# Two norms of a two-block transformer kernel: three of four tile pairs added to x by accumulating transfers

## The chip, the cores and the metric

The kernel runs on one core of a Trainium2 chip. The metric is device time in microseconds (us), lower is better. The core has TensorE (PE: matmuls), VectorE (DVE), ScalarE (ACT), GpSimd (POOL) and SyncE (SP), which work from separate instruction streams and meet at semaphores. SP, ACT and POOL can also issue transfers (DMAs), which 16 DMA engines carry out.

## The reference

Two transformer blocks follow each other on 512 tokens of width 1024, in fp32. The part that matters here is the end of the first block's mixer, its feed-forward layer and the entry of the second block:

```python
def rms_norm(x, g):
    xf = x.astype(jnp.float32)
    y = xf * lax.rsqrt(jnp.mean(xf * xf, axis=-1, keepdims=True) + EPS)
    return (y * g.astype(jnp.float32)).astype(x.dtype)

def first_block(x, ...):
    h = rms_norm(x, attn_pre_norm)
    h = hybrid_mixer(h, ...)
    x = x + rms_norm(h, attn_post_norm)       # double norm 1: this norm ...
    h = rms_norm(x, ffn_pre_norm)             # ... and this one, back to back
    h = conv_ffn(h, ...)
    x = x + rms_norm(h, ffn_post_norm)        # double norm 2: this one ...
    return x

def second_block(x, meta_tokens, ...):
    h = concatenate([meta_tokens, x])          # 16 more tokens, 528 in all
    h = h + 0.5 * swiglu(rmsnorm(h, ffn1_norm), ...)   # ... and this one
```

So there are two places where a branch is normed, added to x, and x is normed again before the next matrix product.

## The kernel before

Activations lie transposed: xT is eight tiles of 128 features by 512 tokens (528 in the second block), k = 0 to 7. Every fp32 product is made of three matmuls in a reduced format: each operand is split into an upper half (ScalarE: h_hi, w_hi) and a lower half, the rest (VectorE: h_lo, w_lo). For each tile k, TensorE does h_hi with w_hi, h_lo with w_hi and h_hi with w_lo. It can begin tile k when `h_lo_done` counts h_lo of that tile.

At a double norm the order is this:

1. TensorE sums the squares of the branch over the features (`sum_tokens`, L2602), ScalarE takes a root and VectorE its reciprocal, and TensorE spreads the result over a PSUM bank (`spread`, L2609).
2. VectorE multiplies the branch (y_merge in norm 1, y_ffn in norm 2) by that bank (L1605; L1954 for single tiles) and adds it to xT (L1610; L1958 for single tiles). Each addition raises the semaphore `x_new`.
3. ScalarE makes h_hi of the new xT (`h_upper`, L841), which is xT times a gain, then the squares for the second norm (`squares`, L857). The first four tiles' squares go to two buffers in tmp and are summed by TensorE (L2629); the others go to late_sq and are summed later.
4. VectorE makes h_lo (`h_lower`, L1565), and TensorE starts the next product on two output tiles at once (`two_units`, L2650): tile k for both, then tile k+1 for both. The second norm's factor is applied to the outputs afterwards, so the product needn't wait for it.

Before step 4 TensorE fills the wait for VectorE and ScalarE with matmuls whose result nobody reads (`keep_busy`, L2616): one ahead of `spread`, and then five in norm 1 or three in norm 2.

The order of each engine is that in which the code is written, without a scheduler. `add_normed` is VectorE's order for both norms: it handles pairs of tiles, and in each round it multiplies the next pair, makes h_lo of the pair before, and then adds. Norm 2 takes tiles 0 and 1 singly (L1952 to L1958) and calls `add_normed` with first=2. POOL's stream issues a transfer of x into xT, one of constants, sets `power`, and then waits for the windows of the second block's feed-forward layer (`ffn2_sums`), where it issues accumulating transfers from the weights in HBM (L782, L785).

Of the kernel before, what the change touches and what calls it, by code (L numbers as in the profile page):

```python
# [10 lines left out]
ALU = mybir.AluOpType  # L11
# [3 lines left out]
P = 128  # L15
DM = 1024
KT = DM // P
SEQ = 512
META = 16
T1, T2 = SEQ, SEQ + META  # L20
# [96 lines left out]
def program(nc, x_d, meta_d, stream_d, params_d, const1_d, const2_d, bias_lhs_d, bias_rhs_d, scratch, out_d):  # L117
    ctx = ExitStack()
    with ctx:
        def alloc(stack, name, shape, dt=F32):  # L120
            return stack.enter_context(nc.sbuf_tensor(name, shape, dt))

        def sem(name):
            return ctx.enter_context(nc.semaphore(name))


        xT = alloc(ctx, "xT", [P, KT, T2])
# [39 lines left out]
        def par(name):  # L167
            a, n = PARAMS[name]
            return params[:, a:a + n]
# [24 lines left out]
        with ExitStack() as s:  # L194
# [5 lines left out]
            with ExitStack() as t:  # L200
                y_merge = alloc(t, "y_merge", [P, KT, SEQ])
# [19 lines left out]
        with ExitStack() as s:  # L221
            y_ffn = alloc(s, "y_ffn", [P, KT, SEQ])
# [52 lines left out]
        ps = ctx.enter_context(nc.psum_tensor("ps", [P, 8, 512], F32))  # L275
# [7 lines left out]
        gain_in, small_in, second_in = sem("gain_in"), sem("small_in"), sem("second_in")  # L283
        x_in = [sem(f"x_in{k}") for k in range(KT)]
        first_in = sem("first_in")
        bias_in, bias_ps, bias_vec_done = sem("bias_in"), sem("bias_ps"), sem("bias_vec_done")
        bias_out, bias_ready = sem("bias_out"), sem("bias_ready")
        lam_dot, lam_exp = sem("lam_dot"), sem("lam_exp")
        zeroed = sem("zeroed")
        sumsq_done, stat_ps, std_done = sem("sumsq_done"), sem("stat_ps"), sem("std_done")  # L290
        inverse_done, spread_done = sem("inverse_done"), sem("spread_done")
        x_new, h_hi_done, h_lo_done = sem("x_new"), sem("h_hi_done"), sem("h_lo_done")
# [52 lines left out]
        def at(i):  # L345

            return slice(i, i + 1) if isinstance(i, int) else bass.ds(i, 1)

        def tile(t, i, n):

            return t[:, at(i), 0:n].rearrange("p a n -> p (a n)")
# [13 lines left out]
        def spreads(r):  # L365

            return {1: 1, 3: 2}.get(r, 3)
# [58 lines left out]
        def blocks1(n):  # L426

            kind, _, b = units1[n]
            return 2 if kind == "D" else min(b + 1, 2)
# [13 lines left out]
        def neg_max1(n):  # L443

            kind, _, b = units1[n]
            return {"A": a_neg[:, b, :], "D": od_r[:, b, :, HD + 1], "B": stat[:, 8 + 4 * (n % 2):12 + 4 * (n % 2)]}[kind]

        def row_sum1(n, k):

            kind, _, b = units1[n]  # L450
            i = 16 + 4 * (n % 2) + k
            return {"A": a_sum[:, b, k:k + 1], "D": od_r[:, b, k, HD:HD + 1], "B": stat[:, i:i + 1]}[kind]
# [63 lines left out]
        def ffn2_base(which, L):  # L516

            return (U_B2 // 2 + RING_LAYER // 2 * L + which * (RING_FF2 + N_MIX + KT) // 2,
                    G_B2 // 2 + GROUPS_LAYER // 2 * L + which * (GROUPS_FF2 + KT) // 2,
                    FF1_TILES + FF2_TILES * (2 * L + which))  # L520
# [216 lines left out]
        def _(pool):  # L737
# [31 lines left out]

            pool.memset(power[:, :], -0.5)  # L770

            def inverse_root(out, mean_square, done):
                nc.gpsimd.tensor_scalar(out, mean_square, EPS, None, ALU.add)
                pool.drain()
                nc.gpsimd.tensor_tensor(out, out, power[0:out.shape[0], 0:out.shape[1]], ALU.pow).then_inc(done, 1)
# [23 lines left out]
            for L in range(LAYERS):  # L799
                ffn2_sums(0, L)  # L800
                pool.wait_ge(small_in, 16)
                pool.drain()
                inverse_root(warm[:, 0:1], eps, carried)
                for k in (0, 1, "m", 2, 3):
                    if k == "m" and L == LAYERS - 1:
                        continue
                    if k == "m":
                        pool.wait_ge(odm_read, L + 1)
                        inverse_root(m_small[:, 2, 0:4], m_small[:, 2, 4:8], m_rstd_done)
                    else:  # L810
                        pool.wait_ge(od_read, ND * L + 4 * k + 4)
                        inverse_root(d_rstd[:, k % 2, :], d_ssq[:, k % 2, :], d_rstd_done)
                for h in range(RET_HEADS):
                    pool.wait_ge(bn_done, 4 * L + h + 1)
                    inverse_root(r_rstd[:, h % 2, :], mv[:, h % 2, :, 1], r_rstd_done)
                ffn2_sums(1, L)
# [3 lines left out]
        def _(act):  # L820
# [18 lines left out]
            def h_upper(q, k, gain_at, n):  # L839

                nc.scalar.activation(h_hi[:, at(k), 0:n].rearrange("p a n -> p (a n)"), tile(xT, k, n), ACT.Identity,  # L841
                                     scale=par("gain")[:, at(gain_at * KT + k)]
                                     ).then_inc(h_hi_done, 1)

            def h_upper_pair(q, k, gain_at, n):

                for i in range(2):
                    h_upper(q, k + i, gain_at, n)
                squares(q, k, n)

            def squares(q, k, n):

                for i in range(2):
                    if k < EARLY_SQ:
                        wait(act, sq_read, EARLY_SQ * (q - 1) + k + i - 1)
                    square = tmp[:, 2 + i, 0:n] if k < EARLY_SQ else late_sq[:, k + i - EARLY_SQ, 0:n]
                    nc.scalar.activation(square, xT[:, k + i, 0:n], ACT.Square).then_inc(sq_tile, 1)  # L857

            def third_hi_first(half, n):
                act.wait_ge(w_arrived[0], 16 * half + 16)  # L860
                act.wait_ge(half_read, n)
                nc.scalar.activation(w_hi[:, 0, 0:BLK], w_raw[:, 0, 0:BLK], ACT.Copy).then_inc(hi_ahead, 1)
# [181 lines left out]
            for k in range(0, KT, 2):  # L1044
                if k == KT - 2:
                    third_hi_first(U_FF1 // 2 + 1, 1)
                act.wait_ge(x_new, k // 2 + 1)
                h_upper_pair(1, k, 2, T1)
            third_hi_rest(U_FF1 // 2 + 1)
            split_hi(*following(U_FF1 // 2, 1))  # L1050
# [76 lines left out]
            for k in range(0, KT, 2):  # L1127
                if k == KT - 2:
                    third_hi_first(ffn2_base(0, 0)[0] + 1, 2)
                for i in range(2):  # L1130
                    act.wait_ge(x_new, KT // 2 + (k + i + 1 if k == 0 else k // 2 + 2))
                    h_upper(2, k + i, 4, T2)
                squares(2, k, T2)
            third_hi_rest(ffn2_base(0, 0)[0] + 1)
# [400 lines left out]
        def _(dve):  # L1535
            V = nc.vector
# [25 lines left out]
            def h_lower(q, k, gain_at, n):  # L1562

                dve.wait_ge(h_hi_done, KT * q + k + 1)
                V.scalar_tensor_tensor(h_lo[:, at(k), 0:n].rearrange("p a n -> p (a n)"), tile(xT, k, n),  # L1565
                                       par("gain")[:, at(gain_at * KT + k)],
                                       h_hi[:, at(k), 0:n].rearrange("p a n -> p (a n)").bitcast(F32),
                                       ALU.mult, ALU.subtract).then_inc(h_lo_done, 1)
# [27 lines left out]
                dve.drain()  # L1596
                V.tensor_tensor(sumsq[:, 0:n], sumsq[:, 0:n], tmp[:, 3, 0:n], ALU.add).then_inc(sumsq_done, 1)

            def add_normed(y, q, gain_at, n, first=0):

                dve.wait_ge(spread_done, spreads(2 * q - 1))
                r = ps[:, 4:5, :].broadcast_to([P, 2, SEQ])
                for k in range(first, KT + 2, 2):
                    if k < KT:
                        V.tensor_tensor(y[:, k:k + 2, :], y[:, k:k + 2, :], r, ALU.mult)  # L1605
                    for i in range(first // 2 if k == first else 0, 2 if k else 0):
                        h_lower(q, k - 2 + i, gain_at, n)
                    dve.drain()
                    if k < KT:
                        V.tensor_tensor(xT[:, k:k + 2, 0:SEQ], xT[:, k:k + 2, 0:SEQ], y[:, k:k + 2, :], ALU.add  # L1610
                                        ).then_inc(x_new, 1)


            V.memset(std[:, :], 0.0).then_inc(zeroed, 1)
# [214 lines left out]
            token_inverse(1)  # L1829
            dve.wait_ge(slot_free[1], G_OUT1 // 2 + KT // 2)  # L1830
            dve.wait_ge(second_in, 32)
            add_normed(y_merge, 1, 2, T1)
            V.memset(u_pad[:, :, 0:2], 0.0)
            third_lo_first(1)
            late_squares(1, T1)
# [5 lines left out]
            for part in range(2):  # L1841
# [72 lines left out]
                with dve.Fori(0, KT // 2) as i:  # L1914
                    for s in range(2):
# [3 lines left out]
                        y = tile(y_ffn, m, SEQ)  # L1919
# [32 lines left out]
            dve.wait_ge(spread_done, spreads(3))  # L1952
            for k in range(2):
                V.tensor_tensor(y_ffn[:, k, :], y_ffn[:, k, :], ps[:, 4, :], ALU.mult)  # L1954
                if k:
                    h_lower(2, 0, 4, T2)
                dve.drain()
                V.tensor_tensor(xT[:, k, 0:SEQ], xT[:, k, 0:SEQ], y_ffn[:, k, :], ALU.add).then_inc(x_new, 1)  # L1958
            add_normed(y_ffn, 2, 4, T2, first=2)
            dve.wait_ge(second_in, 32)  # L1960
            third_lo_first(2)
            late_squares(2, T2)
# [1593 lines left out]
```

## Time and profile before

| what | value |
|---|---|
| median of 3 runs | 3046.74 us (3046.45 to 3046.88) |
| profiled execution, time / span | 3046.71 us / 3045.0 us |
| TensorE busy | 3025.1 us, 99% of the span |
| VectorE busy | 2122.1 us, 70% |
| ScalarE busy | 1451.9 us, 48% |
| GpSimd busy | 191.5 us, 6% |
| TensorE's mean granted clock | 0.998 of full |

The span is the stretch from the first to the last instruction. A timeline row gives start, duration, engine, line, operation, what it writes from what it reads, its shape, how many equal ones are merged (x2), and in brackets how long the engine stood idle before it and what ended that. Merged rows cover the stretch from the first start to the last end. The ends of matmuls are modelled, so starts are the better thing to compare. Norm 1 lies at 500 to 526 us, norm 2 at 1048 to 1075 us.

### The profile page before, as it was taken

To read this page: it belongs to the slowest core of one execution; us is meant where nothing else is said; L and a number is where in the kernel's file an instruction comes from. 1 tells how busy PE (TensorE), PEld (TensorE's weight loads), DVE (VectorE), ACT (ScalarE), POOL (GpSimd) and SP (SyncE) were. 2 spreads that over 40 slices of the span, in tenths; PEclk is the share of its full clock that TensorE was granted. 3 is DMA by queue.
4 is the path that set the end of the run, shared out by engine and by line. 5 is a ranking of instruction groups with operands and counts; after the bars stand their busy time and mean duration, and the time that the engine had idled before them with its cause. 6 is when DMAs were issued, how large, how long until landed. Compare 5 with 4: busy or idle time off the path is not lost.

```text
span 3045.0 us, 55707 instructions
## 1 busy us (share of the span) xinstructions
PE 3025.1 (99%) x20552; PEld 2762.7 (91%) x20552; DVE 2122.1 (70%) x3137; ACT 1451.9 (48%) x2554; POOL 191.5 (6%) x237
## 2 busy tenths in 40 slices
PE   9999999999999999999999999999999999999998
PEld 7778887888888799999999999999999999989998
DVE  5545645773576488877667788868887776788876
ACT  4454424442343265634752455535554465355542
POOL 1000000000000011100000011001110000001100
PEclk9999999999999999999999999999999999999999
DMA  4111222222222266533111476335653321247633
GB/s 161 63 63 63 104 97 98 91 96 97 97 90 97 83 162 181 144 119 104 63 63 63 128 188 177 113 111 167 176 158 111 105 70 63 70 144 191 172 111 119
DMA packets 131033, 347.94 MB, mean 114 GB/s; under 512 B 14798, under 2 KB 16334, under 8 KB 130752
## 3 DMA queue, kind: packets, MB, share of 16 engines
q1 hardware_dynamic: 103536, 292.34, 27.9%
q0 software_dynamic: 27056, 53.16, 10.0%
q8 instruction: 107, 1.75, 0.2%
q14 instruction: 46, 0.38, 0.0%
q10 hardware_dynamic: 288, 0.31, 0.0%
HBM read 343.58 MB, written 2.17 MB: 114 GB/s over the span
## 4 chain that ended last, share of the span: by engine, by line
PE 80%; issue 16%; DVE 2%; ACT 1%; POOL 1%; DVEq 0%; POOLq 0%; DMA 0%; ACTq 0%; SPq 0%
PE ps L2586 26%; PE ps L2706 10%; PE ps L2978 9%; PE ps L2975 8%; PE ps L2976 8%; PE ps L3044 6%; PE ps L3333 3%; PE ps L2723 1%; PE ps L3026 1%; PE ps L3027 1%; PE ps L3028 1%; PE ps L2791 1%; PE ps L3111 1%; PE ps L2650 1%; PE ps L2779 0%
## 5 line engine op out<-in xcount | busy, mean ns | idle before, releaser
L825 ACT ACTIVATE w_hi<-w_raw 128x1024 fp32r<-128x1024 f32 (+1 forms) x326 | 341.7, 1048 | 582.1 <-PE ps L2586 266.8
L1541 DVE TENSOR_TENSOR w_lo<-w_raw,w_hi 128x1024 fp32r<-128x1024 f32 (+1 forms) x334 | 404.0, 1210 | 208.2 <-ACT w_hi L825 201.9
L2586 PE MATMUL ps<-h_hi,w_hi 128*128 128x512 f32 (+1 forms) x832 | 274.6, 358 | 0.3
L2586 PE MATMUL ps<-h_lo,w_hi 128*128 128x512 f32 (+1 forms) x832 | 273.8, 357 | 0.0
L2586 PE MATMUL ps<-h_hi,w_lo 128*128 128x512 f32 (+1 forms) x832 | 272.6, 356 | 0.0
L3111 PE MATMUL ps<-h_hi,w_hi 128*128 128x264 f32 (+1 forms) x864 | 253.8, 294 | 1.2 <-DVE mix L2298 1.1
L3111 PE MATMUL ps<-h_hi,w_lo 128*128 128x264 f32 (+1 forms) x864 | 245.1, 284 | 0.0
L3111 PE MATMUL ps<-h_lo,w_hi 128*128 128x264 f32 (+1 forms) x864 | 244.7, 283 | 0.0
L1182 ACT ACTIVATE h_spare<-ps 128x264 f32<-128x264 f32 (+1 forms) x304 | 118.3, 389 | 136.6 <-PE ps L2978 136.5
L3111 PEld LDWEIGHTS ps<-h_hi,w_hi 128*128 128x128 f32 x864 | 162.6, 188 | 12.0 <-issue 7.9
L2978 PE MATMUL ps<-t_hi,w_lo 128*128 128x264 f32 (+1 forms) x608 | 173.2, 285 | 0.0
L2975 PE MATMUL ps<-t_hi,wx_hi 128*128 128x264 f32 (+1 forms) x608 | 171.9, 283 | 1.2 <-DVE wx_lo L2002 1.2
L2978 PE MATMUL ps<-h_hi,w_lo 128*128 128x264 f32 (+1 forms) x608 | 173.1, 285 | 0.0
L2976 PE MATMUL ps<-t_lo,w_hi 128*128 128x264 f32 (+1 forms) x608 | 172.6, 284 | 0.0
L2975 PE MATMUL ps<-h_hi,w_hi 128*128 128x264 f32 (+1 forms) x608 | 172.5, 284 | 0.0
L2975 PE MATMUL ps<-t_hi,w_hi 128*128 128x264 f32 (+1 forms) x608 | 172.2, 283 | 0.0
L2978 PE MATMUL ps<-t_hi,wx_lo 128*128 128x264 f32 (+1 forms) x608 | 172.1, 283 | 0.0
L2586 PEld LDWEIGHTS ps<-h_hi,w_hi 128*128 128x128 f32 x832 | 147.3, 188 | 27.1 <-DVE w_lo L1541 1.0
L2976 PE MATMUL ps<-h_lo,w_hi 128*128 128x264 f32 (+1 forms) x608 | 171.9, 283 | 0.0
L2976 PE MATMUL ps<-t_lo,wx_hi 128*128 128x264 f32 (+1 forms) x608 | 171.5, 282 | 0.0
L2586 PE MATMUL ps<-f_lo,w_hi 128*128 128x512 f32 (+1 forms) x564 | 171.5, 342 | 0.0
L2586 PE MATMUL ps<-f_hi,w_hi 128*128 128x512 f32 (+1 forms) x564 | 171.1, 341 | 0.0
(477 smaller groups left out, 8708.0 us busy)
## 6 DMA issues: line engine op xcount, KB each, us to landing
w_raw<-in_stream SPq DMA_DIRECT2D x384, 512.0 KB, 3.3
s_raw<-in_stream SPq DMA_DIRECT2D x152, 256.0 KB, 4.3
s_raw<-in_stream POOLq DMA_DIRECT2D x152, 256.0 KB, 3.8
tmp<-in_stream SPq DMA_DIRECT2D x76, 256.0 KB, 4.8
w_raw<-in_stream SPq DMA_DIRECT2D x32, 256.0 KB, 2.6
w_mix<-in_stream SPq DMA_DIRECT2D x24, 256.0 KB, 3.4
w_mix<-in_stream SPq DMA_DIRECT2D x12, 512.0 KB, 4.6
w_mix<-in_stream POOLq DMA_DIRECT2D x24, 256.0 KB, 4.7
```

The source lines that it names most:

```text
L825: nc.scalar.activation(w_hi[:, s, 0:n], w_raw[:, s, 0:n], ACT.Copy).then_inc(hi_done, 1)
L1182: nc.scalar.activation(copies[:, slot, :], ps[:, bank_no, 0:hn], ACT.Copy, scale=scale).then_inc(copied, 1)
L1541: V.tensor_tensor(w_lo[:, s, 0:n], w_raw[:, s, 0:n], w_hi[:, s, 0:n].bitcast(F32), ALU.subtract).then_inc(lo_done, 1)
L2586: last = T.matmul(out[:, p, :], w[:, s, j * P:(j + 1) * P], x[:, k, c0:c1], start=start and j == 0 and r == 0, stop=stop and j == len(ks) ...
L2650: last = T.matmul(outs[u][:, p, :], w[:, u, k * P:(k + 1) * P], x[:, k, c0:c1], start=k == 0 and t == 0, stop=k == KT - 1 and t == 2)
L2706: last = T.matmul(out, w[:, s, k * P:(k + 1) * P], x[:, k, 0:SEQ], start=k == 0 and r == 0, stop=k == KT - 1 and r == 2)
L2975: T.matmul(ps[:, out, 0:hn], w_up[:, c], x_up[:, k0 + j, cols], start=start and j == 0, stop=False, skip_group_check=shared)
L2976: T.matmul(ps[:, out, 0:hn], w_up[:, c], x_low[:, k0 + j, cols], start=False, stop=False, skip_group_check=shared)
L2978: last = T.matmul(ps[:, out, 0:hn], w_low[:, c], x_up[:, k0 + j, cols], start=False, stop=stop and j == KH - 1, skip_group_check=shared)
L3044: last = T.matmul(ps[:, number[name], 0:hn], w[:, d % 2, c], x[:, k, cols], start=name not in begun, stop=ends and r == 2 and D_CLOSE[p][n ...
L3111: last = T.matmul(out, w[:, s, k * P:(k + 1) * P], x[:, k, cols], start=k == 0 and r == 0, stop=k == KT - 1 and r == 2)
L3333: last = T.matmul(bank((6, 0)[s], n_out)[:, p, :], w[:, s, k * P:(k + 1) * P], x[:, k % 4, c0:c1], start=first and k == ks[0] and r == 0, ...
```

## The change

Tiles 0 and 1 are still multiplied and added by VectorE. For the pairs (2,3), (4,5) and (6,7), VectorE only multiplies; it does the three multiplications one after the other and raises `x_new` after each. POOL waits for each and issues a transfer that adds the pair of y, in SBUF, to the pair of xT, in SBUF (512 KB each). Each pair's transfer has a semaphore of its own, three that earlier loads used (`small_in`, `bias_in`, `second_in`), and ScalarE waits for that one in place of `x_new`. VectorE makes all eight h_lo after the three multiplications.

```diff
+        pair_in = {2: (small_in, 16), 4: (bias_in, 32), 6: (second_in, 32)}
...
             pool.memset(power[:, :], -0.5)
+
+            def branch_add(y, norm):
+                for k in range(2, KT, 2):
+                    pool.wait_ge(x_new, (1, 6)[norm] + k // 2)
+                    pool.dma_start(xT[:, k:k + 2, 0:SEQ], y[:, k:k + 2, :], accum_op=ALU.add).then_inc(pair_in[k][0], 16)
+
+            branch_add(y_merge, 0)
+            branch_add(y_ffn, 1)
...
-                act.wait_ge(x_new, k // 2 + 1)
+                if k == 0:
+                    act.wait_ge(x_new, 1)
+                else:
+                    act.wait_ge(pair_in[k][0], pair_in[k][1] + 16)
                 h_upper_pair(1, k, 2, T1)
...
                 for i in range(2):
-                    act.wait_ge(x_new, KT // 2 + (k + i + 1 if k == 0 else k // 2 + 2))
+                    if k == 0:
+                        act.wait_ge(x_new, 5 + i)
+                    else:
+                        act.wait_ge(pair_in[k][0], pair_in[k][1] + 32)
                     h_upper(2, k + i, 4, T2)
...
-            def add_normed(y, q, gain_at, n, first=0):
-
-                dve.wait_ge(spread_done, spreads(2 * q - 1))
+            def scaled_pairs(y):
+
                 r = ps[:, 4:5, :].broadcast_to([P, 2, SEQ])
-                for k in range(first, KT + 2, 2):
-                    if k < KT:
-                        V.tensor_tensor(y[:, k:k + 2, :], y[:, k:k + 2, :], r, ALU.mult)
-                    for i in range(first // 2 if k == first else 0, 2 if k else 0):
-                        h_lower(q, k - 2 + i, gain_at, n)
-                    dve.drain()
-                    if k < KT:
-                        V.tensor_tensor(xT[:, k:k + 2, 0:SEQ], xT[:, k:k + 2, 0:SEQ], y[:, k:k + 2, :], ALU.add
-                                        ).then_inc(x_new, 1)
+                for k in range(2, KT, 2):
+                    V.tensor_tensor(y[:, k:k + 2, :], y[:, k:k + 2, :], r, ALU.mult).then_inc(x_new, 1)
+
+            def first_normed(y):
+
+                dve.wait_ge(spread_done, spreads(1))
+                V.tensor_tensor(y[:, 0:2, :], y[:, 0:2, :], ps[:, 4:5, :].broadcast_to([P, 2, SEQ]), ALU.mult)
+                dve.drain()
+                V.tensor_tensor(xT[:, 0:2, 0:SEQ], xT[:, 0:2, 0:SEQ], y[:, 0:2, :], ALU.add).then_inc(x_new, 1)
+                scaled_pairs(y)
...
-            add_normed(y_merge, 1, 2, T1)
+            first_normed(y_merge)
+            for k in range(KT):
+                h_lower(1, k, 2, T1)
...
             for k in range(2):
                 V.tensor_tensor(y_ffn[:, k, :], y_ffn[:, k, :], ps[:, 4, :], ALU.mult)
-                if k:
-                    h_lower(2, 0, 4, T2)
                 dve.drain()
                 V.tensor_tensor(xT[:, k, 0:SEQ], xT[:, k, 0:SEQ], y_ffn[:, k, :], ALU.add).then_inc(x_new, 1)
-            add_normed(y_ffn, 2, 4, T2, first=2)
+            scaled_pairs(y_ffn)
+            for k in range(KT):
+                h_lower(2, k, 4, T2)
```

VectorE's instructions at norm 1 before, from the first multiplication of y_merge on:

```order
L1605 TENSOR_TENSOR y_merge<-y_merge,ps 128x1024
L1610 TENSOR_TENSOR xT<-xT,y_merge 128x2x512
L1605 TENSOR_TENSOR y_merge<-y_merge,ps 128x1024
L1565 SCALAR_TENSOR_TENSOR h_lo<-xT,params,h_hi 128x512 x2
L1610 TENSOR_TENSOR xT<-xT,y_merge 128x2x512
L1605 TENSOR_TENSOR y_merge<-y_merge,ps 128x1024
L1565 SCALAR_TENSOR_TENSOR h_lo<-xT,params,h_hi 128x512 x2
L1610 TENSOR_TENSOR xT<-xT,y_merge 128x2x512
```

And the same place in the changed kernel, whose lines have other numbers (L1623 and L1618 multiply, L1625 adds, L1580 makes h_lo):

```order
L1623 TENSOR_TENSOR y_merge<-y_merge,ps 128x1024
L1625 TENSOR_TENSOR xT<-xT,y_merge 128x2x512
L1618 TENSOR_TENSOR y_merge<-y_merge,ps 128x1024 x3
L1580 SCALAR_TENSOR_TENSOR h_lo<-xT,params,h_hi 128x512 x8
L1850 MEMSET u_pad 128x2x2
L1588 TENSOR_TENSOR w_lo<-w_raw,w_hi 128x512
```

One multiplication stood between the first addition and the first h_lo; now three do. Three additions are gone from VectorE.

VectorE at norm 2 before, where the first two tiles are single:

```order
L1954 TENSOR_TENSOR y_ffn<-y_ffn,ps 128x512
L1958 TENSOR_TENSOR xT<-xT,y_ffn 128x512
L1954 TENSOR_TENSOR y_ffn<-y_ffn,ps 128x512
L1565 SCALAR_TENSOR_TENSOR h_lo<-xT,params,h_hi 128x528
L1958 TENSOR_TENSOR xT<-xT,y_ffn 128x512
L1605 TENSOR_TENSOR y_ffn<-y_ffn,ps 128x1024
L1565 SCALAR_TENSOR_TENSOR h_lo<-xT,params,h_hi 128x528
```

And in the changed kernel:

```order
L1971 TENSOR_TENSOR y_ffn<-y_ffn,ps 128x512
L1973 TENSOR_TENSOR xT<-xT,y_ffn 128x512
L1971 TENSOR_TENSOR y_ffn<-y_ffn,ps 128x512
L1973 TENSOR_TENSOR xT<-xT,y_ffn 128x512
L1618 TENSOR_TENSOR y_ffn<-y_ffn,ps 128x1024 x3
L1580 SCALAR_TENSOR_TENSOR h_lo<-xT,params,h_hi 128x528 x8
```

The first h_lo stood ahead of the second addition; now the second addition and three double multiplications stand ahead of it.

## Rows read from the trace of the kernel before

**Rows 1.** The page's busy times: engine, us, share of the span, instructions.
```profile
PE 3025.1 (99%) x20552; PEld 2762.7 (91%) x20552; DVE 2122.1 (70%) x3137; ACT 1451.9 (48%) x2554; POOL 191.5 (6%) x237
```

**Rows 2.** Timeline of norm 1: start, us, engine, line, operation.
```profile
506.21 5.31 PE L2616 MATMUL ps<-params 128*128 128x512 f32 x10
506.55 1.22 DVE L1605 TENSOR_TENSOR y_merge<-y_merge,ps 128x1024 f32<-128x1024 f32 x1 [2.21 <-PE ps L2609]
507.85 1.23 DVE L1610 TENSOR_TENSOR xT<-xT,y_merge 128x1024 f32<-128x1024 f32 x1
508.99 1.22 DVE L1605 TENSOR_TENSOR y_merge<-y_merge,ps 128x1024 f32<-128x1024 f32 x1
509.11 1.33 ACT L841 ACTIVATE h_hi<-xT,params 128x512 fp32r<-128x512 f32 x2 [5.50 <-DVE xT L1610]
...
510.12 1.41 DVE L1565 SCALAR_TENSOR_TENSOR h_lo<-xT,params,h_hi 128x512 fp32r<-128x512 f32 x2
...
511.02 0.73 PE L2650 MATMUL ps<-h_hi,w_hi 128*128 128x512 f32 x1
...
512.75 1.02 PE L2629 MATMUL ps<-tmp,params 128*128 128x512 f32 x2
...
514.99 1.02 PE L2629 MATMUL ps<-tmp,params 128*128 128x512 f32 x2
...
525.92 0.39 PE L2586 MATMUL ps<-h_hi,w_hi 128*128 128x512 f32 x1
```

**Rows 3.** Timeline of norm 2, same columns.
```profile
1055.09 3.92 PE L2616 MATMUL ps<-params 128*128 128x512 f32 x6
...
1056.19 0.69 DVE L1958 TENSOR_TENSOR xT<-xT,y_ffn 128x512 f32<-128x512 f32 x1
...
1056.80 0.68 DVE L1954 TENSOR_TENSOR y_ffn<-y_ffn,ps 128x512 f32<-128x512 f32 x1
...
1057.75 0.77 DVE L1565 SCALAR_TENSOR_TENSOR h_lo<-xT,params,h_hi 128x528 fp32r<-128x528 f32 x1 [0.27 <-ACT h_hi L841]
...
1058.66 0.59 PE L2650 MATMUL ps<-h_hi,w_hi 128*128 128x264 f32 x2
...
1060.75 1.13 PE L2629 MATMUL ps<-tmp,params 128*128 128x264 f32 x4 [0.30 <-ACT tmp L857]
...
1063.18 1.05 PE L2629 MATMUL ps<-tmp,params 128*128 128x264 f32 x4
...
1065.87 1.06 PE L2629 MATMUL ps<-tmp,params 128*128 128x264 f32 x4
...
1068.21 1.05 PE L2629 MATMUL ps<-tmp,params 128*128 128x264 f32 x4
```

**Rows 4.** The page on transfers: queue, packets, MB, share; issues, KB, us to landing.
```profile
q0 software_dynamic: 27056, 53.16, 10.0%
...
w_raw<-in_stream SPq DMA_DIRECT2D x384, 512.0 KB, 3.3
s_raw<-in_stream POOLq DMA_DIRECT2D x152, 256.0 KB, 3.8
```

**Rows 5.** Stretches: us, TensorE busy (x), granted clock, DMA share, GB/s.
```profile
501.00:502.00 1.00, 0.00 (x0) 1.00 0.42 168
...
504.00:505.00 1.00, 0.88 (x4) 0.75 0.00 0
...
507.00:508.00 1.00, 1.00 (x3) 0.55 0.13 49
...
1048.00:1049.00 1.00, 0.00 (x0) 1.00 0.00 0
...
1050.00:1051.00 1.00, 0.81 (x6) 0.81 0.00 0
...
1057.00:1058.00 1.00, 1.00 (x4) 0.77 0.00 0
...
511.00:526.00 15.00, 15.00 (x59) 1.00 0.00 0
1059.00:1075.00 16.00, 15.64 (x114) 1.00 0.00 1
```

## The prediction

> **What bounds the kernel now.** I read the page's busy times first: TensorE is busy for 3025.1 of 3045.0 us [rows 1], so only what makes TensorE wait or run slower can move the time, and work taken off VectorE gains nothing by itself. Then I read the timelines of the two norms, the only places that the change touches [rows 2, 3]. The reader is to see what TensorE waits for there.
>
> In norm 1 the fillers run up to the first real matmul (their modelled end lies past its start, so I take 511.0), the first h_lo starts at 510.12, and the first real matmul starts at 511.02 [rows 2]. From there TensorE is busy for 15.00 of 15.00 us [rows 5]. Its rhythm says the same: squares and the tile behind them take 2.24 us (512.75 to 514.99), and the last three tiles, which have no squares ahead, (525.92 - 512.75 - 4 x 2.24) / 3 = 1.40 each, so squares cost 0.84 [rows 2]. VectorE's pairwise order feeds it just in time, and no wait remains that a faster feed could remove.
>
> In norm 2 the first matmul is at 1058.66, after the first h_lo (1057.75, 0.77 long) [rows 3]. Here there are small waits. The undisturbed step is 1068.21 - 1065.87 = 2.34 us. Tile 1 took 1063.18 - 1060.75 = 2.43 and tile 2 took 1065.87 - 1063.18 = 2.69, which is 0.09 and 0.35 too much. Tile 0 took 1060.75 - 1058.66 = 2.09, and the row behind it names 0.30 of that as a wait for ScalarE's squares [rows 3]. Together 0.74 us is to be won in norm 2, and nothing in norm 1.
>
> **The change part by part: when TensorE starts.** TensorE's first tile needs the first h_lo. In norm 1 one multiplication stood between the first addition and that h_lo; now three stand there. One takes 510.12 - 508.99 = 1.13 us from start to start, so the first h_lo starts at 508.99 + 3 x 1.13 = 512.38 rather than 510.12: +2.26 us [rows 2]. TensorE follows 0.90 us after its start, as before: 513.28. The fillers are as many as before and cover nothing of it, since they end at about 511.0.
>
> In norm 2 the second addition, too, moves ahead of the first h_lo. The second multiplication starts at 1056.80 and takes 0.68; an addition follows its multiplication by that time plus 0.08 (507.85 - 506.55 - 1.22), so at 1057.56. The next instruction starts 0.61 after an addition (1056.80 - 1056.19), at 1058.17. Three multiplications later it is 1061.56, against 1057.75 before: +3.81 us [rows 2, 3]. TensorE starts at 1062.47.
>
> **What the late start gives back.** With the other h_lo bunched behind the first one, and the squares of tiles 0 and 1 made long before, the waits of 0.74 us in norm 2 go. Net 3.81 - 0.74 = +3.07 there and +2.26 in norm 1, 5.33 us for both. Queued behind the three multiplications on VectorE are the eight h_lo and then the lower half of the next weights and the sum of the late squares. TensorE, which uses these, is 2.3 or 3.8 us later itself, and it never stood idle for them in 511 to 526 [rows 5], so they stay hidden.
>
> **The transfers.** Each adds 512 KB: 128 partitions times two rows of 2 KB, 256 packets, 16 for each DMA engine. The trace shows no accumulation from SBUF. It shows 256 KB accumulated from HBM on the same queue in 3.8 us from issue to landing. A packet there costs 10.0% of 3045 x 16 us over 27056, or 0.18 us, for about 2 KB [rows 4]. So 256 KB are 8 packets for each DMA engine, 1.4 of the 3.8 us, and 512 KB take 3.8 + 1.4 = 5.2 us. That is the nearest row, and I take it. Below stands the plain load of 512 KB with 3.3 us [rows 4]; above I double everything, 10.4 us. The DMA engines are otherwise idle in both norms (share 0.00) [rows 5].
>
> The second pair's multiplication ends at 508.99 + 1.22 = 510.21 in norm 1. Its transfer lands at about 515.5; ScalarE takes 0.7 for h_hi (two took 1.33) and VectorE 0.75 for h_lo (two took 1.41), so that tile 2 is ready at 517.0. TensorE wants it at 513.28 + 1.73 (tile 0) + 2.24 (tile 1) + 0.84 (squares) = 518.1 [rows 2]. That leaves 1.1 us. In norm 2: 1058.17 + 1.22 = 1059.39, landed 1064.6, ready 1066.2, wanted at 1062.47 + 1.79 (tile 0 without its wait) + 2.34 + 0.84 = 1067.4: 1.2 us [rows 3]. The later pairs land every 2.9 us (16 packets), while TensorE spends 4.5 us on a pair and only falls further behind them. So at 5.2 us the transfers cost nothing; at 3.3 us they cost nothing either.
>
> A rule of the Trainium skill speaks against the change: "SBUF — State Buffer", section "SBUF: two separate sides", says in its box on the "DVE blocks DMA" trap that GpSimd can't write a transfer's descriptors while VectorE holds the port pair that the two share in a two-port mode. By the same page ("Who interferes with whom") an instruction with one SBUF input outside those modes doesn't contend, and these multiplications read y in SBUF and the factor in PSUM; no row here shows the two side by side. What it would cost if it applied stands under rival 3, worked out from rows.
>
> **The clock.** The granted clock fell twice near these places. TensorE was idle from 501 on, and the clock fell in 504 to 505 (mean 0.75, so at about 504.5) and was back in 507 to 508 (0.55: at 507.9), 3.4 us. It was idle from before 1048.0, and the clock fell at about 1050.6 (0.81) and was back at about 1057.5 (0.77), 6.8 us [rows 5]. These are the levels 1.2 and 2.4 GHz: matmuls take twice as long. A fall came 2.6 to 3.5 us after the start of the idle time.
>
> The change adds two idle stretches ahead of dense work: about 511.0 to 513.3 (2.3 us) and 1058.6 to 1062.5 (3.9 us). The second is longer than either of these. By the same lag the clock falls at 1061.2 to 1062.1 and is back after 3.4 to 6.8 us, at 1064.6 to 1068.9. That overlaps real matmuls by 2.1 to 6.4 us, of which half is lost: 1.1 to 3.2, and I take 2.1. The first stretch is shorter and lies between fillers and dense matmuls; the fall at 504.5 had an idle stretch followed only by small matmuls and gaps. I leave it out and price it at 1.7 us (half of 3.4) as a rival.
>
> "TensorE: Matmul & The Clock Gate" in the Trainium skill, Part 1, says that the low clock is the default and activity releases it; the rows agree with it (low after idle, full again after fillers).
>
> **Sum.** 2.26 + 3.07 + 2.1 = 7.4 us on the profiled execution's 3046.71 us, which stands at the median of the runs (3046.74): 3054.1 us.
>
> **Rivals.**
> 1. No fall of the clock: 3046.7 + 5.3 = 3052.0. For it: the fillers right before the gap; the waits of 0.3 to 0.5 us inside norm 2 left the clock at 1.00 [rows 5]. Against: 3.9 us is longer than the idle time seen before either fall. Chance 0.22.
> 2. The clock falls in both norms: 7.4 + 1.7, so 3055.8. For it: 2.3 us is close to the idle time before 1050.6. Chance 0.17.
> 3. The transfers are slow and take TensorE's place as the bound. From 6.3 us to landing they decide. At 10.4 us with 5.7 us between pairs the second pair's tile is 4.1 us late in each norm, and the last pair's another 2 x (5.7 - 4.5) = 2.4: up to 6.5 a norm, 13 in all. A middle value, 8 us with packets as in the rows, costs 1.7 a norm: with the late starts and 1 us for the clock (a slower TensorE waits less), 3046.7 + 5.3 + 3.4 + 1 = 3056.4; the full one is 3065. The same middle value comes out if VectorE's multiplications hold up the issue: the first transfer is then issued 2 x 1.13 us later and tile 2 is 1.2 us late in each norm, 3055.4 with the clock's 1 us. For it: a source in SBUF is new here. Against it: the issues of before took their 3.8 us with VectorE 70% busy [rows 1, 4]. Chance 0.15, of which 0.03 for the held issue.
> 4. Not slower. One mechanism: TensorE's stretch of 511 to 526 is paced by VectorE after all, as matmul ends are modelled, and the late start is regained because the eight h_lo now stand in a row, 0.71 us each (1.41 for two), where a pair of tiles took VectorE 2 x 1.23 + 1.41 = 3.9 us. It gives back 2.26 and 3.07, so 3046.7, and it decides only if 2.24 us a tile is VectorE's pace. Against it: VectorE's pair takes 3.9 us, TensorE's 4.48, and the last tiles run at 1.40 each [rows 2]. Chance 0.04.
>
> **How the numbers follow.** The forecast has 0.42. The measurement can tell about 0.2% of this kernel, 6.1 us, from no change. Rival 1 (5.3) falls below it, rival 4 too, and the low end of the forecast (5.3 + 1.1 = 6.4) is close to it, so "same" gets 0.28, "faster" 0.01, "slower" 0.71. The range goes from 3050.8 (rival 1 with a little less than its sum) to 3059.5 (rival 3 at its middle and somewhat more), which leaves out rival 4 and the slow end of rival 3.
>
> **What would show it.** In the changed profile: TensorE's first matmul of `two_units` 2.3 and 3.8 us later behind its fillers; a new wait of TensorE for h_lo of about 2.2 and 3.9 us; transfers of 512 KB that land in about 5.2 us; no wait for tiles 2, 4 and 6; a stretch at half clock from about 1062 on. The prediction is wrong if the first h_lo doesn't stand behind three multiplications, if a transfer takes more than 6.3 us, or if the clock stays full (then by 2 us).

## The result, and the profile after

| kernel | median, us | lowest to highest | ratio to before, 95% interval |
|---|---|---|---|
| before | 3046.43 (11 runs) | 3044.36 to 3046.88 | |
| changed | 3053.12 (11 runs) | 3049.89 to 3055.16 | 1.0024 [1.0016, 1.0031] |

The change makes the kernel slower: the median is 6.7 us higher (0.22%; the ratio in the table, 1.0024, is an estimate over all runs), and the interval lies clear of 1. The forecast was 3054.1, in a range of 3050.8 to 3059.5. The profiled execution took 3052.12 us, 5.4 more than that of before.

VectorE and TensorE at norm 1 of the changed kernel (columns as in [rows 2]):

```profile
506.49 1.22 DVE L1623 TENSOR_TENSOR y_merge<-y_merge,ps 128x1024 f32<-128x1024 f32 x1 [2.22 <-PE ps L2626]
...
508.93 3.48 DVE L1618 TENSOR_TENSOR y_merge<-y_merge,ps 128x1024 f32<-128x1024 f32 x3
512.32 1.41 DVE L1580 SCALAR_TENSOR_TENSOR h_lo<-xT,params,h_hi 128x512 fp32r<-128x512 f32 x2
516.40 1.41 DVE L1580 SCALAR_TENSOR_TENSOR h_lo<-xT,params,h_hi 128x512 fp32r<-128x512 f32 x2 [2.68 <-ACT h_hi L850]
```

```profile
506.15 5.29 PE L2633 MATMUL ps<-params 128*128 128x512 f32 x10
513.21 0.47 PE L2667 MATMUL ps<-h_hi,w_hi 128*128 128x512 f32 x1 [1.77 <-DVE h_lo L1580]
...
514.67 1.02 PE L2646 MATMUL ps<-tmp,params 128*128 128x512 f32 x2
...
516.92 1.02 PE L2646 MATMUL ps<-tmp,params 128*128 128x512 f32 x2
...
527.86 0.39 PE L2603 MATMUL ps<-h_hi,w_hi 128*128 128x512 f32 x1
```

The three multiplications stand where one stood in [rows 2], and TensorE has a new wait of 1.77 us for the first h_lo. It doesn't wait for tile 2: the first of the two h_lo from 516.40 is there at about 517.1, and TensorE, after the squares at 516.92, comes to tile 2 at about 517.8.

Norm 2 of the changed kernel, as in [rows 3]:

```profile
1057.18 0.69 DVE L1973 TENSOR_TENSOR xT<-xT,y_ffn 128x512 f32<-128x512 f32 x1
...
1059.15 3.48 DVE L1618 TENSOR_TENSOR y_ffn<-y_ffn,ps 128x1024 f32<-128x1024 f32 x3
1062.54 1.44 DVE L1580 SCALAR_TENSOR_TENSOR h_lo<-xT,params,h_hi 128x528 fp32r<-128x528 f32 x2
1066.60 1.45 DVE L1580 SCALAR_TENSOR_TENSOR h_lo<-xT,params,h_hi 128x528 fp32r<-128x528 f32 x2 [2.62 <-ACT h_hi L850]
```

```profile
1063.45 0.48 PE L2667 MATMUL ps<-h_hi,w_hi 128*128 128x264 f32 x2 [3.99 <-DVE h_lo L1580]
...
1080.40 0.41 PE L2603 MATMUL ps<-h_hi,w_hi 128*128 128x264 f32 x2
```

TensorE's first matmul comes 6.27 us after the first addition's start (1063.45 - 1057.18), where it was 2.47 (1058.66 - 1056.19) [rows 3]: 3.80 later, behind a wait of 3.99.

The granted clock around it, answering to [rows 5] (columns as there; 1.00 is 2.4 GHz, 0.50 is 1.2 GHz, and a value between them is a stretch that holds both):

```profile
1054.00:1055.00 1.00, 1.00 (x4) 0.50 0.26 33
1057.00:1058.00 1.00, 1.00 (x3) 0.82 0.00 0
...
1063.00:1064.00 1.00, 0.55 (x4) 1.00 1.13 197
1064.00:1065.00 1.00, 1.00 (x8) 0.60 1.10 178
1066.00:1067.00 1.00, 1.00 (x4) 0.50 1.08 184
1067.00:1068.00 1.00, 1.00 (x7) 0.70 1.07 190
```

One stretch at 1.2 GHz, of 3.4 us in place of 6.8, lies at 1054 to 1057.4 under the small matmuls and fillers. A new one lies at 1064.2 to 1067.6, under real matmuls.

Transfers, first the page's queue row, then the two groups of the new transfers, and then the times from issue to landing, of norm 1 and of norm 2:

```profile
q0 software_dynamic: 28688, 56.31, 10.9%
```

```profile
L776 POOL DMA_DIRECT2D xT<-y_merge x3: 1241/1361/1457, 510.4 to 512.7; - x3
L776 POOL DMA_DIRECT2D xT<-y_ffn x3: 1197/1282/1382, 1060.7 to 1062.9; - x3
...
DMA to landing us min/median/max: 5.2/6.9/8.4
...
DMA to landing us min/median/max: 5.1/8.2/9.7
```

The queue has 3.15 MB more than in [rows 4], six times 512 KB. The first of each three lands after 5.2 and 5.1 us; the others queue behind it.

**Where the time went.** Three marks in each norm divide it: TensorE's sum over tokens, VectorE's first multiplication, TensorE's first real matmul, and its first matmul after the double unit. For the profiled executions, in us:

| | before, norm 1 | changed | before, norm 2 | changed |
|---|---|---|---|---|
| sum to first multiplication | 4.29 | 4.31 | 5.24 | 4.10 |
| multiplication to first real matmul | 4.47 | 6.72 | 3.23 | 7.04 |
| first real matmul to the next unit | 14.90 | 14.65 | 16.29 | 16.95 |

The middle row holds the cost of the order, +2.25 and +3.81. The sums of the columns differ by 2.02 and 3.33, 5.35 of the 5.4 us between the profiled executions. The first row carries the clock: how much of a low stretch hits the matmuls ahead of the multiplication. The last row carries the low stretch under real matmuls and, against it, the small waits that are gone. Nothing was changed between the sum and norm 2's first multiplication, and still that stretch took anything from 3.0 to 5.6 us in the profiles of this document. So the 1.14 us that it is shorter here are nothing to count on.

The marks not shown so far are these, of the kernel before: the sums over tokens of both norms, and norm 2's first multiplication and next unit.

```profile
502.26 1.05 PE L2602 MATMUL ps<-params,norm_work 128*128 128x1 f32 x8 [1.49 <-DVE norm_work L1827]
...
1050.19 1.49 PE L2602 MATMUL ps<-params,norm_work 128*128 128x1 f32 x8 [2.44 <-DVE norm_work L1586]
...
1055.43 0.69 DVE L1954 TENSOR_TENSOR y_ffn<-y_ffn,ps 128x512 f32<-128x512 f32 x1 [3.25 <-PE ps L2609]
...
1074.95 0.41 PE L2586 MATMUL ps<-h_hi,w_hi 128*128 128x264 f32 x2
```

And of the changed kernel:

```profile
502.18 1.05 PE L2619 MATMUL ps<-params,norm_work 128*128 128x1 f32 x8 [1.49 <-DVE norm_work L1842]
...
1052.31 1.05 PE L2619 MATMUL ps<-params,norm_work 128*128 128x1 f32 x8 [2.44 <-DVE norm_work L1601]
...
1056.41 0.69 DVE L1971 TENSOR_TENSOR y_ffn<-y_ffn,ps 128x512 f32<-128x512 f32 x1 [2.50 <-PE ps L2626]
```

### The profile page after: what moved, and what is told of

It reads as the page before. It is cut to its first block, busy times and chain, and to the rows that moved or that the text cites. A ratio compares the mean times of both kernels' runs of the same rounds, so it can differ in the third digit from the quotient of the medians.

```text
span 3050.4 us, 55699 instructions
## 1 busy us (share of the span) xinstructions
PE 3025.2 (99%) x20552; PEld 2763.1 (91%) x20552; DVE 2115.3 (69%) x3131; ACT 1453.8 (48%) x2554; POOL 199.1 (7%) x243
## 4 chain that ended last, share of the span: by engine, by line
PE 79%; issue 16%; DVE 3%; ACT 1%; POOL 1%; DVEq 1%; POOLq 0%; DMA 0%; ACTq 0%
PE ps L2603 25%; PE ps L2723 9%; PE ps L2995 8%; PE ps L2992 8%; PE ps L2993 8%; PE ps L3061 6%; PE ps L3350 3%; PE ps L2740 1%; PE ps L3043 1%; PE ps L3044 1%; PE ps L3045 1%; PE ps L2808 1%; PE ps L2667 1%; PE ps L3128 1%; DVE w_lo L1556 0%
```

## The experiments

Each kernel ran together with the kernel before on the same chip. Where the measured times of two runs are compared, the differences to their own kernel before are used. Those medians of before lay between 3045.89 and 3046.62, and the intervals are some 0.09% (2.7 us) to either side, so differences of a microsecond are read from the profiles. A profile is one execution, and where the low stretches of the clock fall in it differs from one execution to the next. The theory: the loss is the late first h_lo, with a part of the clock, and the transfers cost nothing because the late start covers them. The rival: the transfers hold TensorE.

### The order without the transfers

The kernel before with VectorE's order changed and its additions kept (`added` waits for the multiplications and adds one pair):

```diff
-                for k in range(first, KT + 2, 2):
...
+                for k in range(2, KT, 2):
+                    V.tensor_tensor(y[:, k:k + 2, :], y[:, k:k + 2, :], r, ALU.mult)
+                for k in range(0, KT, 2):
+                    for i in range(2):
+                        h_lower(q, k + i, gain_at, n)
+                    if k + 2 < KT:
+                        added(k + 2)
...
-                if k:
-                    h_lower(2, 0, 4, T2)
```

> No transfers: VectorE makes all additions itself, but runs the three multiplications of pairs 2, 4 and 6 ahead of the first h_lo, as the changed kernel does. Theory of the late start: the same delays of the first matmul (2.3 and 3.8 us), so 3052.5 to 3053.5, the time of the changed kernel. Rival, that the transfers are what costs: then this kernel is clearly faster than 3053, at most 1 to 2 us above 3046.4.

3053.10 us over nine runs (ratio 1.0025 [1.0015, 1.0035]), as expected: the changed kernel's time without a single transfer. In its profile the first real matmul follows the first multiplication by 6.72 us in norm 1 (506.25 to 512.97) and by 7.03 in norm 2 (1057.38 to 1064.41), as in the changed kernel. The wait at norm 2:

```profile
1064.41 0.48 PE L2655 MATMUL ps<-h_hi,w_hi 128*128 128x264 f32 x2 [3.80 <-DVE h_lo L1565]
```

The order alone is enough for the whole loss.

### The transfers without the order

The changed kernel with h_lo of tiles 0 and 1 back in their places. `early` makes h_lo of tiles 0 and 1 in norm 1, and of tile 1 in norm 2:

```diff
                 for k in range(2, KT, 2):
                     V.tensor_tensor(y[:, k:k + 2, :], y[:, k:k + 2, :], r, ALU.mult).then_inc(x_new, 1)
+                    if k == 2:
+                        early()
...
+                if k:
+                    h_lower(2, 0, 4, T2)
```

> The transfers stay, but VectorE makes h_lo of tiles 0 and 1 at the places they had before the change (behind the first multiplication of pair 2 in norm 1; ahead of the second addition and behind that multiplication in norm 2). If the loss came from the late first h_lo alone and transfers cost nothing at any place, this kernel is back at 3046.4. My theory: the late start hid the transfers. TensorE starts at 511.0 and 1058.7 again, but pair 2 lands 5.3 us after its multiplication, so that tile 2 comes about 1.4 us (norm 1) and 3 us (norm 2) after TensorE wants it: 3050.5 (3049.5 to 3052.5, with a clock that may fall in the wait of norm 2). If transfers and ScalarE had been what held TensorE in the changed kernel, it would stay at 3053.

3052.62 us (1.0023 [1.0014, 1.0032]). I expected 3050.5, and my upper bound was 3052.5. TensorE starts early again, at 511.02 and 1059.64, and then it waits for tile 2 in both norms:

```profile
511.02 0.47 PE L2671 MATMUL ps<-h_hi,w_hi 128*128 128x512 f32 x1 [0.19 <-DVE h_lo L1580]
...
512.49 1.02 PE L2650 MATMUL ps<-tmp,params 128*128 128x512 f32 x2
...
514.72 1.02 PE L2650 MATMUL ps<-tmp,params 128*128 128x512 f32 x2
517.08 0.50 PE L2671 MATMUL ps<-h_hi,w_hi 128*128 128x512 f32 x1 [1.34 <-DVE h_lo L1580]
...
1064.15 1.05 PE L2650 MATMUL ps<-tmp,params 128*128 128x264 f32 x4
1068.68 0.51 PE L2671 MATMUL ps<-h_hi,w_hi 128*128 128x264 f32 x2 [3.48 <-DVE h_lo L1580]
```

1.34 and 3.48 us were forecast as 1.4 and 3. Most of the rest is the clock, which the 3050.5 left out: a stretch at 1.2 GHz now lies within norm 2's product, behind the wait. A mean clock of 0.86 over 12 us is 3.4 us at the low level, so 1.7 us lost, as much as the changed kernel loses at 1064.2 to 1067.6:

```profile
1068.00:1080.00 12.00, 11.32 (x73) 0.86 0.35 61
```

So the change has two faults, and each hides the other: with the late order the transfers are free, and with the early order they are the bound and cost as much. That the two prices are the same is chance: the waits for tile 2 are 1.34 + 3.48 = 4.8 us, and the late start costs 2.25 - 0.25 + 3.81 - 0.97 = 4.8 at full clock (the terms follow below). The rival is half right. Taking one of the two away shows nothing in the median.

### Shorter transfers

The same kernel, each pair's transfer cut in two of 256 KB, one a tile, each with a semaphore of its own, for which ScalarE waits tile by tile:

```diff
-                    pool.dma_start(xT[:, k:k + 2, 0:SEQ], y[:, k:k + 2, :], accum_op=ALU.add)...
+                    for i in range(2):
+                        pool.dma_start(xT[:, k + i, 0:SEQ], y[:, k + i, :], accum_op=ALU.add)...
```

> Early h_lo of tiles 0 and 1 (the kernel with that alone took 3052.6), and each pair's transfer is cut in two of 256 KB, one a tile. If the length of a transfer goes by its bytes, tile 2 lands 3.8 us after its issue instead of 5.1, and TensorE's waits for it (1.3 us in norm 1, 3.5 in norm 2) shrink by 1.3 each: 3050.0 (3049 to 3051). If the time is latency or GpSimd's issuing, which is now done twice, nothing is won: 3052.6 or more.

3048.23 us (1.0008 [0.9999, 1.0017]), faster than the 3049 to 3051 expected. Against its own kernel before it is at +1.6 where the kernel with pairs is at +6.7, 5.1 us less; between the profiled executions it is 4.3 less (3048.23 against 3052.50). The times from issue to landing of its transfers in both norms, and its one wait for h_lo:

```profile
DMA to landing us min/median/max: 3.2/4.8/7.1
```

```profile
1066.16 0.51 PE L2676 MATMUL ps<-h_hi,w_hi 128*128 128x264 f32 x2 [1.65 <-DVE h_lo L1585]
```

The first landing is 3.2 us in norm 1 and 3.5 in norm 2, where that of a pair was 5.0 and 5.4. Norm 1 has no wait left and norm 2 has 1.65. That explains 1.34 + 1.83 = 3.2 of the 4.3 us between the profiles. The clock holds the rest: here it stays full from 1058 to 1080, while the kernel with pairs lost 1.7 us there. (The two together are 0.6 more than 4.3; small terms go the other way, such as a first real matmul that comes 0.2 us later in norm 1.) So in the early order the time to landing is what costs, with the clock behind the wait.

### More fillers

The changed kernel with `keep_busy(7 if n == T1 else 6)` in place of 5 and 3.

> The changed kernel with more unread matmuls ahead of the first real one: 7 instead of 5 in norm 1, 6 instead of 3 in norm 2, 0.85 us each, so that TensorE idles about 0.5 and 1.8 us instead of 2.2 and 4.0. If the granted clock takes part of the loss (1.3 us of the 6.7), the median falls to 3051.8 or so and the runs lie closer together than the 5.3 us of the changed kernel (3049.9 to 3055.2). If the clock takes no part, nothing changes: 3053.1. If the fillers run at half clock in norm 2 they end too late and it gets slower, up to 3054.

3051.44 us (1.0018 [1.0009, 1.0027]), as expected, and the runs lie at 3049.41 to 3051.87. All 11 are below ten of the 11 of the changed kernel. Against its own kernel before it is at +5.55, and the changed one at +6.69; that difference of 1.1 us is smaller than the intervals. The clock from 1058 to 1080 in the profiled execution, which was the fastest of the 11 (3049.41):

```profile
1058.00:1064.00 6.00, 3.98 (x18) 1.00 0.49 83
1064.00:1068.00 4.00, 4.00 (x29) 1.00 1.10 186
1068.00:1080.00 12.00, 12.00 (x94) 1.00 0.20 34
```

Here norm 2's product runs at full clock and takes 15.32 us from first matmul to the next unit:

```profile
1062.49 0.48 PE L2667 MATMUL ps<-h_hi,w_hi 128*128 128x264 f32 x2 [2.02 <-DVE h_lo L1580]
...
1077.81 0.41 PE L2603 MATMUL ps<-h_hi,w_hi 128*128 128x264 f32 x2
```

The changed kernel took 16.95, so the clock cost 1.63 in its profiled execution. The kernel before took 16.29 at full clock, so the bunched h_lo gave back 0.97 us. The first real matmul still follows the first multiplication by 6.72 and 7.03 us, and the median is still 5.5 us above the kernel before: fillers cover idle time, not the late start.

### Idle time without a late start

The kernel before with `keep_busy(2 if n == T1 else 0)`, and nothing else changed.

> The kernel before with 2 instead of 5 fillers in norm 1 and none instead of 3 in norm 2; all real work in its old order. TensorE idles some 2.6 us before each product, and no real instruction comes later. If idle time costs only through the clock, the price of it stands here alone: a stretch at 1.2 GHz under real matmuls, 1 to 2.5 us a norm, 3048.5 to 3051. If an idle time of 2 to 4 us has no price of its own, 3046.4.

3046.00 us (1.0001 [0.9992, 1.0010]), as before. This was a miss: I had given 3048.5 to 3051 to the clock. The clock does fall under real matmuls in its profiled execution (3047.64 us, the third slowest of 11), in both norms:

```profile
510.00:515.00 5.00, 4.23 (x10) 0.66 0.00 0
...
1054.00:1058.00 4.00, 0.72 (x4) 0.50 0.36 128
1058.00:1064.00 6.00, 5.91 (x23) 0.52 0.01 3
```

In the profiled execution norm 2's product took 17.96 us rather than 16.29, but the first multiplication came 3.55 us after the sum rather than 5.24. So +1.67 and -1.69 cancel there. In norm 1 nothing cancels: the product took 16.24 us rather than 14.90. The kernel before has its own low stretches, under the small matmuls and fillers of both norms. Whether the fillers of the kernel before are worth nothing in general, or the stretches only fell well in these runs, stays open.

### One norm at a time

> The change at norm 1 alone; norm 2 as before. Late start: TensorE 2.2 us later, nothing given back: 3048.1 over a kernel before at 3045.9, and up to 3049 with a part of the clock's price. If the two norms were not independent (the clock at norm 2 shifted by norm 1), another time than this would be seen.

> The change at norm 2 alone; norm 1 as before. Late start of 3.8 us less the small waits of 0.74: 3049.0, and with a stretch at half clock under real matmuls, which I expect mostly here, 3050 to 3051. Together with the kernel for norm 1 alone the two differences should add up to the 7.2 us of the changed kernel.

The edits of the change at one norm each, without the other. Norm 1 alone: 3049.05 us (1.0011 [1.0002, 1.0020]), +2.6. Norm 2 alone: 3051.44 us (1.0018 [1.0009, 1.0027]), +5.0. Both are as expected. The sum is 7.6 where both together cost 6.7; with intervals of 2.7 us that is no difference. Their profiles show the waits for the first h_lo, those of norm 1 alone and of norm 2 alone (who waits, for whom, us in total, times, longest):

```profile
PE ps L2678 <- DVE h_lo L1576: 1.8, 1, 1.8
```

```profile
PE ps L2676 <- DVE h_lo L1576: 3.6, 1, 3.6
```

In the profile of norm 1 alone the low clock reached the product of norm 1 (514.6 to 518), which took 16.27 us rather than 14.65.

### One pair only

The kernel before, where only pair (6,7) is added by a transfer. Its multiplication stands behind that of pair (4,5), and all h_lo keep their order:

```diff
-                    if k < KT:
+                    if k < KT - 2:
                         V.tensor_tensor(y[:, k:k + 2, :], y[:, k:k + 2, :], r, ALU.mult)
+                    if k == KT - 4:
+                        V.tensor_tensor(y[:, KT - 2:, :], y[:, KT - 2:, :], r, ALU.mult).then_inc(y_scaled, 1)
...
+                pool.dma_start(xT[:, KT - 2:, 0:SEQ], y[:, KT - 2:, :], accum_op=ALU.add).then_inc(second_in, 16)
```

> Only the last pair (6,7) is added by a transfer; everything else in the old order, with its multiplication right behind that of pair 4. The first h_lo is not late, and the transfer has some 6 us before TensorE wants tile 6, so it should be hidden. h_lo of tile 2 comes 1.1 us later, which just fits in norm 1 and costs up to 1.1 us in norm 2: 3046 to 3047, against 3053 of the changed kernel. If transfers cost by themselves (ScalarE's or TensorE's accesses slowed while they run), it is above 3048.

3046.71 us (1.0005 [0.9996, 1.0014]), as expected and no gain. The transfer of norm 1 is issued at 515.08 and lands after 4.9 us, that of norm 2 after 5.0:

```profile
515.08 1.24 POOL L775 DMA_DIRECT2D xT<-y_merge  x1 [52.80 <-DVE y_merge L1618]
```

ScalarE takes the pair at 520.26, directly behind its other work. The wait that remains in norm 2 is the forecast one, for tile 2's h_lo behind the extra multiplication; in norm 2's product it costs 1.1 us (17.42 rather than 16.29). The profiled execution (3046.59 us) is no slower for it, because in it the clock stayed full ahead of norm 1's multiplication and fell for 3.4 rather than 6.8 us ahead of norm 2's:

```profile
PE ps L2663 <- DVE h_lo L1576: 1.2, 1, 1.2
```

### The first h_lo earlier

The opposite of the change, without transfers: in norm 1, too, VectorE multiplies and adds tiles 0 and 1 singly, and ScalarE makes their h_hi singly, with 3 or 4 fillers in place of 5 (the last lines are those of the kernel with 4).

```diff
-            add_normed(y_merge, 1, 2, T1)
+            dve.wait_ge(spread_done, spreads(1))
+            for k in range(2):
+                V.tensor_tensor(y_merge[:, k, :], y_merge[:, k, :], ps[:, 4, :], ALU.mult)
+                if k:
+                    h_lower(1, 0, 2, T1)
+                dve.drain()
+                V.tensor_tensor(xT[:, k, 0:SEQ], xT[:, k, 0:SEQ], y_merge[:, k, :], ALU.add).then_inc(x_new, 1)
+            add_normed(y_merge, 1, 2, T1, first=2)
...
-                keep_busy(5 if n == T1 else 3)
+                keep_busy(4 if n == T1 else 3)
```

> The opposite of the change, without transfers: the kernel before, but norm 1 also takes tiles 0 and 1 singly, as norm 2 does, with 3 fillers in place of 5. If the first h_lo is what norm 1 waits for, TensorE starts 1.2 us earlier (at 509.8), of which 0.3 to 0.7 may go to new waits for tiles 0 to 2: 3045.1 (3044.5 to 3045.7) against 3045.9. If norm 1 is bound by VectorE's or TensorE's total in it, or by the clock, nothing changes: 3045.9.

> The kernel before with tiles 0 and 1 taken singly in norm 1, with 4 fillers instead of the 3 of the run before (3045.1). Order theory: norm 1's product ends 0.4 us earlier than in the kernel before, so 0.4 us faster, 3045.5 to 3046; too small to be told surely. Clock rival: the gain of 1.3 us with 3 fillers came from the number of fillers; then 4 fillers give it back and it is at 3046.4.

3045.11 us with 3 fillers (0.9998 [0.9989, 1.0007]) and 3044.03 us with 4 (0.9995 [0.9986, 1.0004]). Neither is a gain that these runs can tell. The first matmul follows the first multiplication by 3.14 us instead of 4.47, as the first h_lo's place says. In the kernel with 3 fillers:

```profile
506.67 0.69 DVE L1836 TENSOR_TENSOR y_merge<-y_merge,ps 128x512 f32<-128x512 f32 x1 [2.62 <-PE ps L2618]
```

```profile
509.81 0.47 PE L2659 MATMUL ps<-h_hi,w_hi 128*128 128x512 f32 x1 [0.70 <-DVE h_lo L1567]
...
511.88 1.10 PE L2638 MATMUL ps<-tmp,params 128*128 128x512 f32 x2 [0.43 <-ACT tmp L857]
...
515.41 0.50 PE L2659 MATMUL ps<-h_hi,w_hi 128*128 128x512 f32 x1 [0.19 <-DVE h_lo L1567]
...
525.60 0.40 PE L2595 MATMUL ps<-h_hi,w_hi 128*128 128x512 f32 x1
```

The product then takes 15.79 us instead of 14.90, since tiles 1 and 2 come too late for the earlier start. From the first multiplication to the next unit 0.44 us is left of 1.33. This is what the original order in norm 1 trades: its late start feeds TensorE without a wait. The medians lie 1.3 and 2.6 us below their own kernels before, more than the 0.4 of the order, and with 4 fillers outside what I expected (3045.5 to 3046). The profiles show where the rest lies: in both, norm 2 ran at full clock ahead of its first multiplication, which came 3.05 and 3.04 us after the sum rather than 5.24. Why is open; nothing at norm 2 was changed. The clock rival, that a fourth filler would give the gain back, is not borne out.

## Why the prediction was right

- **TensorE's start.** Forecast 2.26 and 3.81 us late; measured 2.25 (6.72 - 4.47) and 3.81 (7.04 - 3.23). The run with the order alone shows that this is the cause.
- **What the late start gives back.** I took 0.74 us in norm 2 and nothing in norm 1. Measured: 0.97 in norm 2 at full clock (16.29 - 15.32), and 0.25 in norm 1 (14.90 - 14.65). After the wait, tile 0 takes 514.67 - 513.21 = 1.46 us, where it took 512.75 - 511.02 = 1.73 behind the fillers [rows 2]. I had taken 1.73 as fixed. It holds the tail of the fillers, which a low clock had stretched to 5.31 us: with early h_lo the same ten filler matmuls took 4.61 us, and tile 0, again from 511.02, took 512.49 - 511.02 = 1.47. So norm 1 did have something to give back, a quarter of a microsecond. In norm 2 the tail is the other part beside the waits: tile 0 without its wait took 1.79 us before and 1064.03 - 1062.49 = 1.54 with more fillers, which end before it.
- **The transfers.** Forecast 5.2 us to landing for the first, measured 5.2 and 5.1. Forecast 2.9 us between pairs: that held in norm 1, but in norm 2 of the changed kernel the second pair landed 4.2 us after the first (issued at about 1061.8, landed after 8.2; the first issued at 1060.66, landed after 5.1). Why is open. Since TensorE spends 4.5 us on a pair, it still had no wait. That TensorE wouldn't wait for the transfers held. The slack for tile 2 in norm 1 was smaller than the 1.1 us of the forecast: h_lo of tile 2 ends at 516.40 + 0.75 = 517.15 and was wanted at 516.92 + 0.84 = 517.76, so 0.6 us. The faster tile 0 took 0.27 of the difference, and the rest is h_lo 0.15 later and TensorE 0.07 earlier than forecast.
- **The issue next to VectorE's multiplications.** GpSimd began the first issue at 510.45, while VectorE was in the second of the three multiplications, 0.3 us after the first had ended. The transfer landed after 5.2 us, inside the 4.9 to 5.4 of the issues that began beside an h_lo of VectorE. So the trap that the Trainium skill describes ("SBUF — State Buffer", "SBUF: two separate sides") did not show. That agrees with the same page's remark ("Who interferes with whom") on instructions with one SBUF input.
- **The clock.** Forecast: a fall at 1061.2 to 1062.1, until 1064.6 to 1068.9, for 2.1 us in norm 2 and none in norm 1. In the profiled execution it fell at about 1064.2, was back at about 1067.6, and cost 1.63 us. It fell later than forecast, 4.7 us after TensorE had gone idle (1056.07 + 3.39 = 1059.46) and not 2.6 to 3.5, so the lag taken from two falls was no rule. The low stretch ahead of norm 2's multiplication shrank at the same time and gave 1.14 back (5.24 - 4.10), which the forecast had not counted. So the profiled execution is only 5.4 us above that of before, next to the 5.3 of rival 1, although the clock did fall. Over the runs the difference of the medians, 6.7, stands 1.9 above the 4.8 us that the order costs at full clock (2.25 - 0.25 + 3.81 - 0.97). That is near the forecast 2.1, but the interval of the ratio (4.9 to 9.4 us) allows anything from 0.1 to 4.6, and the mechanism is less simple than one added stretch: that the size came out is partly luck. In the profiles of the order alone and of norm 1 alone the low clock reached norm 1's product as well, so rival 2 describes some executions. The 11 runs of the kernel before fall into two groups, four at 3044.4 to 3044.7 and seven at 3046.2 to 3046.9. The distance of some 2 us is what the low stretch ahead of norm 2's multiplication costs (5.24 against the 3.04 of another profile), but no run of the lower group was profiled, so that this is the cause is not shown.

## What to carry to other kernels

When an engine's wait ends with the first of a row of pieces, what counts is the length of the chain to that first piece. Freeing the feeding engine of later work (here three additions) was worth nothing, and every instruction moved ahead of the first piece cost its full time. Two late paths can hide each other: test each alone, and read the waits, because taking one away may leave the median where it was. Time covered by fillers is still lost time.

## What the runs showed of the hardware

- A transfer that adds 512 KB from SBUF to SBUF landed 4.9 to 5.4 us after its issue where nothing was queued ahead of it, and one of 256 KB after 3.2 and 3.5 us. An accumulation of 256 KB from HBM took 3.8 [rows 4].
- While these transfers ran the record shows the DMA engines fully busy (share 1.08 at 184 GB/s in 1066 to 1067), where plain loads in the kernel before reached 410 GB/s at a share of 1.01 (506 to 507).
- Without waits the same matmuls took 15.32 us at full clock and 16.95 with a stretch at 1.2 GHz among them. Where that stretch falls differed between the profiles. The runs spread over 2.5 us in the kernel before, 5.3 in the changed one and 2.5 with more fillers. That idle time beside real matmuls makes the spread is not shown: the order alone, with the same late start, spread over 3.2 us (nine runs), and the kernel before with fewer fillers over 3.7.
